# Block 2's mixer in another order: attention heads between the projections, the compressed branch added later, the output product input tile by input tile

## The chip, the cores and the metric

One core of one Trainium2 chip runs the whole program. The metric is device microseconds of one execution; the time before is the median of three runs. TensorE is called PE here, VectorE DVE, ScalarE ACT, GpSimd POOL, and SyncE (which issues the DMAs) SP. TensorE's granted clock has two levels here, 1.0 (2.4 GHz) and 0.5 (1.2 GHz).

## What is computed

Two layers of a first transformer block and then two layers of a second one, on 256 tokens of width 1024, in float32. The change lies in the mixer of the second block, which runs once per layer:

```python
proj = h @ w_in                 # fox q,k,v,f; nsa q, three key/value pairs, gates; dilated q,k,v
log_f = log_sigmoid(ff + b_forget)
o_fox = fox_attention(...)      # 4 heads, bias from the running sum of log_f
k_cmp = nsa_compress(kc, ...)   # gelu(windows @ w1) @ w2, the same for v
o = gb[..., 0:1] * o_c + gb[..., 1:2] * o_s + gb[..., 2:3] * o_w   # 8 nsa heads: compressed + selected + window
o_dil = dilated_attention(...)  # 4 heads
mix = concatenate([o_fox, o_nsa, o_dil], -1)
return mix @ w_out              # 1024 x 1024
```

With 256 tokens every selected block is taken, so the selected and the window branch are both causal attention, over other keys and values.

## The kernel before, in words

Float32 products are made exact enough by splitting both operands in a high and a low part and adding three products (`product`, L592 to L594). The weights come as a **stream of units** of mostly 128 x 2048 numbers (1 MB). For each unit SP loads `raw` (two slots, L555), ACT copies it to `w_hi` (L565, called *hi* here), DVE subtracts to get `w_lo` (L571, called *lo*). `w_hi` and `w_lo` have four slots (`SPLIT_SLOTS`): hi of unit s waits until the products that read unit s - 4 are done, and the load of unit s waits for lo of unit s - 2. Both engines issue a split at the step that uses the unit three places earlier (`AHEAD = 3`, `split.until`).

Everything in the mixer follows one written list of steps, `STEPS2`. PE (`mixer2_pe`), ACT (`mixer2_act`) and DVE (`mixer2_dve`) walk the same list, each in strict order, and do their part of each step. Steps: `f0` to `f8` are pairs of transposed projections (48 products each, `f8` 24); `va`, `vb` the values by token; `R` rotates (rope) the tiles of an `f`; `ca`, `cmp` the compressing products, `ct` and `c2` what follows them, `SC` and `TC` the compressed branch's scores and its probabilities; `cum` the running sums of the forget gate. 24 attention heads follow (8 selected, 8 window, 4 fox, 4 dilated): `S n` makes the scores of head n, `T n` transposes its probabilities, `V n` or `W n` multiplies them with the values (`W` closes a tile of heads). For a head, DVE scales, adds the bias and takes the row maximum (L900 to L904, *max*), ACT takes the exponential (L909, L911, *exp*), DVE inverts the sums, ACT scales (L931, L933, *norm*), PE transposes (L1487), ACT copies `probs_t` (L1579, *copy*), PE multiplies (L1496, L1497). ACT does norm of head n - 1 right behind exp of head n.

Before, all projections come first (`MIX2_ORDER`), then the 24 heads with little beside them, in rotation S n, T n-2, V n-3, and at last the output product `O`: five units over output tiles, each tile summed over eight input tiles (k). The compressed branch's value product (L1493) opens the bank in which the other two branches add up. After `O`, ACT and DVE must have split the first four units of the feed-forward weights before they go on to the norm (`norm_act_root`, L663 to L667; `post_norm_dve`, L1712).

## Time and profile before

| | us |
|---|---|
| median of 3 runs (lowest, highest) | 2330.72 (2327.86, 2332.34) |
| the profiled execution, its own time | 2333.56 |
| its span from first to last instruction | 2331.7 |
| PE busy, share of the span | 2067.8 (89%) |
| DVE busy | 1464.4 (63%) |
| ACT busy | 1161.9 (50%) |
| mean granted TensorE clock | 0.923 |

Matmuls are pipelined, so a busy PE is not a PE at its peak. Times within the execution are given in microseconds from the span's start. The two mixers of block 2 lie at about 1417 to 1650 (layer 0) and 1870 to 2109 (layer 1).

### The profile page before, as it was taken

The numbers are of one execution on the slowest core, as the hardware profiler recorded it, in microseconds if no ns is written. First come the engines' busy times: TensorE is split into PE (matmuls) and PEld (weight loads), VectorE is DVE, ScalarE is ACT, GpSimd is POOL, SyncE is SP. The second block draws the span as 40 slices with busy tenths as digits, with TensorE's granted clock in tenths as the row PEclk, the third lists the DMA queues.
The fourth block names the chain that finished last, engine by engine and source line by source line (L and its number), as shares of the span: only waits on it lengthen the run. The fifth ranks groups of instructions, "written<-read, shape, count | busy, mean of one in ns | idle before, by whom it ended". The sixth has DMA issues, their size and how long they took to land.

```text
span 2331.7 us, 40004 instructions
## 1 busy us (share of the span) xinstructions
PE 2067.8 (89%) x15496; PEld 1958.7 (84%) x15496; DVE 1464.4 (63%) x2070; ACT 1161.9 (50%) x1812; POOL 149.2 (6%) x167
## 2 busy tenths in 40 slices
PE   6999877879999999878879998888699988996998
PEld 6999867879999999867879997855699987566998
DVE  5665698656655656698656655653597466435963
ACT  5445644444445444744444445445565444555743
POOL 0071000000000001000000001000200000002000
PEclk9999989989999999989989998968899989578999
DMA  5555323345555545333344553501254535012643
GB/s 205 182 168 180 127 100 109 122 161 178 173 171 185 191 156 170 128 112 107 128 170 170 172 180 132 188 22 36 82 208 152 190 110 177 1 54 91 215 137 116
DMA packets 53823, 329.83 MB, mean 141 GB/s; under 512 B 5968, under 2 KB 6736, under 8 KB 28496
## 3 DMA queue, kind: packets, MB, share of 16 engines
q1 hardware_dynamic: 53712, 328.34, 40.7%
q8 instruction: 71, 1.16, 0.2%
q14 instruction: 40, 0.33, 0.0%
HBM read 327.27 MB, written 1.05 MB: 141 GB/s over the span
## 4 chain that ended last, share of the span: by engine, by line
PE 57%; DVE 16%; ACT 11%; DVEq 5%; issue 5%; DMA 4%; POOLq 1%; POOL 1%; ACTq 0%; SPq 0%
PE bank L592 16%; PE bank L594 16%; PE bank L593 16%; DVE w_lo L571 7%; ACT w_hi L565 5%; DMA raw<-in_w 4%; DVE conv L1213 2%; DVEq L1207 2%; DVEq L902 1%; PE bank L1496 1%; PE bank L604 1%; PE bank L606 1%; PE bank L1487 1%; PE bank L613 1%; PE bank L1483 1%
## 5 line engine op out<-in xcount | busy, mean ns | idle before, releaser
L571 DVE TENSOR_TENSOR w_lo<-raw,w_hi 128x2048 fp32r<-128x2048 f32 (+2 forms) x360 | 719.8, 2000 | 437.4 <-ACT w_hi L565 435.2
L592 PE MATMUL bank<-h_hi,w_hi 128*128 128x256 f32 x2704 | 780.9, 289 | 24.1 <-DVE w_lo L571 22.9
L593 PE MATMUL bank<-h_lo,w_hi 128*128 128x256 f32 x2704 | 772.6, 286 | 0.0
L594 PE MATMUL bank<-h_hi,w_lo 128*128 128x256 f32 x2704 | 772.3, 286 | 0.0
L565 ACT ACTIVATE w_hi<-raw 128x2048 fp32r<-128x2048 f32 (+2 forms) x360 | 601.4, 1672 | 223.8 <-DMA raw<-in_w 168.0
L592 PEld LDWEIGHTS bank<-h_hi,w_hi 128*128 128x128 f32 x2704 | 527.7, 195 | 27.7 <-DVE w_lo L571 17.7
L593 PEld LDWEIGHTS bank<-h_lo,w_hi 128*128 128x128 f32 x2704 | 527.4, 195 | 1.1
L594 PEld LDWEIGHTS bank<-h_hi,w_lo 128*128 128x128 f32 x2704 | 526.7, 195 | 0.0
L592 PE MATMUL bank<-hid_hi,w_hi 128*128 128x256 f32 x1056 | 297.5, 282 | 6.5 <-DVE conv L1804 6.5
L593 PE MATMUL bank<-hid_lo,w_hi 128*128 128x256 f32 x1056 | 297.2, 281 | 0.0
L594 PE MATMUL bank<-hid_hi,w_lo 128*128 128x256 f32 x1056 | 297.1, 281 | 0.0
L592 PEld LDWEIGHTS bank<-hid_hi,w_hi 128*128 128x128 f32 x1056 | 200.4, 190 | 6.9 <-issue 6.9
L593 PEld LDWEIGHTS bank<-hid_lo,w_hi 128*128 128x128 f32 x1056 | 200.4, 190 | 0.0
L594 PEld LDWEIGHTS bank<-hid_hi,w_lo 128*128 128x128 f32 x1056 | 200.3, 190 | 0.0
L786 ACT ACTIVATE scaled<-scaled 128x256 f32<-128x256 f32 x88 | 36.8, 418 | 264.0 <-DVE scaled L822 264.0
L715 POOL TENSOR_TENSOR acc<-sq 128x256 f32<-128x256 f32 x15 | 12.8, 855 | 1594.7 <-ACT sq L708 1594.5
L1213 DVE SCALAR_TENSOR_TENSOR conv<-glu,vec,conv 128x256 f32<-128x256 f32 x240 | 107.0, 481 | 10.5 <-issue 0.9
L708 ACT ACTIVATE sq<-x 128x256 f32<-128x256 f32 (+1 forms) x88 | 36.3, 413 | 143.3 <-DVE x L852 95.6
L822 DVE TENSOR_TENSOR scaled<-bank,rinv 128x512 f32<-128x512 f32 x88 | 60.7, 689 | 66.6 <-PE bank L594 41.5
L604 PE MATMUL bank<-h_hi,w_hi 128*128 128x256 f32 x192 | 55.9, 322 | 50.2 <-DVE w_lo L571 20.4
L909 ACT ACTIVATE probs<-probs,row 128x128 f32<-128x128 f32 x64 | 25.7, 401 | 137.0 <-DVE row L904 136.8
L627 PE MATMUL bank<-h_hi,w_hi 128*128 128x256 f32 x224 | 66.1, 295 | 29.0 <-DVE h_lo L682 29.0
(347 smaller groups left out, 3272.6 us busy)
## 6 DMA issues: line engine op xcount, KB each, us to landing
raw<-in_w SPq DMA_DIRECT2D x196, 1024.0 KB, 4.8
raw<-in_w SPq DMA_DIRECT2D x96, 704.0 KB, 4.0
raw<-in_w SPq DMA_DIRECT2D x52, 768.0 KB, 4.1
raw<-in_w SPq DMA_DIRECT2D x12, 512.0 KB, 3.5
raw<-in_w SPq DMA_DIRECT2D x4, 576.0 KB, 3.7
x<-in_x SPq DMA_DIRECT2D x1, 1024.0 KB, 4.9
out<-x SPq DMA_DIRECT2D x4, 256.0 KB, 2.4
const<-in_const SPq DMA_DIRECT2D x1, 548.0 KB, 5.5
```

The costliest lines, as they stand in the source:

```text
L565: act.activation(w_hi[:, s % SPLIT_SLOTS, 0:n], raw[:, s % RAW_SLOTS, 0:n], ACT.Copy).then_inc(stream.hi_ready.sem, 1)
L571: dve.tensor_tensor(w_lo[:, s % SPLIT_SLOTS, 0:n], raw[:, s % RAW_SLOTS, 0:n], w_hi[:, s % SPLIT_SLOTS, 0:n].bitcast(F32), ALU.subtract).t ...
L592: pe.matmul(out, hi, x_hi, start=start, stop=False)
L593: pe.matmul(out, hi, x_lo, start=False, stop=False)
L594: return pe.matmul(out, lo, x_hi, start=False, stop=stop)
L604: pe.matmul(out, w_hi[:, s % SPLIT_SLOTS, at], h_hi[:, k], start=k == 0 and half == 0, stop=False, skip_group_check=half == 1)
L627: pe.matmul(out, w_hi[:, s % SPLIT_SLOTS, at], h_hi[:, k], start=k == 0 and half == 0, stop=False, skip_group_check=skip)
L708: act.activation(sq[:, parity], src, ACT.Square).then_inc(nm.sq_ready.sem, 1)
L786: act.activation(scaled[:, parity, 0:T], scaled[:, parity, 0:T], ACT.Silu).then_inc(silu_ready.sem, 1)
L822: dve.tensor_tensor(halves(scaled[:, parity]), halves(bank[:, :]), by_r(2), ALU.mult).then_inc(work.freed["v"].sem, 1)
L1207: dve.drain()
L1213: last = dve.scalar_tensor_tensor(conv[:, t], glu[:, t, j:j + T], w, conv[:, t], ALU.mult, ALU.add)
```

## The change

`MIX2_ORDER` and `MIX2_FILL` go. In their place stand nine first steps and a table of what is laid beside which head step. The projections that the first heads need come first; the others, the compressing products and the compressed branch lie between heads 0 and 14. The last key pair is rotated in the second step of the list rather than later. The compressed branch no longer opens the heads' bank: sixteen selected and window heads are copied to `scr` (ACT), and two new steps `J` (one per two tiles) multiply the compressed values, add them to `scr` (DVE) and split the sum. The output product is cut by input tile: six new steps `K`, one input tile each into all eight output tiles (24 products), lie between heads 16 and 23, and the four `O` steps at the end bring the last two input tiles (12 products each). So all four output units stay in the four split slots from the first `K` to the end. The series for log(1 + e) is cut in pieces of three operations, laid into head steps 5 to 10.

```diff
-MIX2_ORDER = [("f", 0), ("f", 1), ("f", 2), ("R", 0), ("f", 3), ("R", 1), ("f", 8), ("R", 2), ("va", 0), ("R", 3),
+MIX2_FIRST = [("f", 1), ("f", 2), ("f", 3), ("R", 1), ("f", 0), ("R", 3), ("R", 2), ("vb", 0), ("vb", 1)]
+MIX2_BESIDE = {0: [("R", 0)], 1: [("f", 8)], 3: [("va", 0)], 4: [("va", 1)], 5: [("ca", 0), ("cmp", 0)], 6: [("f", 4)],
+               7: [("ca", 1), ("cmp", 1)], 8: [("f", 5), ("ct", 0)], 9: [("c2", 0)], 10: [("SC", 0), ("f", 6)], 11: [("cum", 0)],
+               12: [("TC", 0), ("f", 7)], 13: [("cum", 1), ("R", 6)], 14: [("R", 7), ("J", 0)], 16: [("K", 0)], 17: [("K", 1)],
+               19: [("J", 1)], 20: [("K", 2)], 22: [("K", 3)], 24: [("K", 4)], 26: [("K", 5)]}
...
         if n - 3 >= 0:
             s.append(values(n - 3))
-        if fill:
-            s.append(fill.pop(0))
-    return s + [("O", i) for i in range(5)]
+        s += MIX2_BESIDE.get(n, [])
+    return s + [("O", i) for i in range(4)]
...
-O2_UNITS = [(0, 1), (2, 3), (4, 5), (6,), (7,)]
+O2_UNITS = [(0, 1), (2, 3), (4, 5), (6, 7)]
...
+UNIT_ORDER2 = [g for g in STEPS2 if g[0] in ("f", "va", "vb", "ca", "cmp", "O")]
...
# mixer2_pe
+                if g == ("K", 0):
+                    weights_ready(pe, at2 + UNIT_OF2["O", 3])
...
-                    if what == "sel" and e == 0:
-                        pe.wait_ge(*own_ready(l, 1))
-                        pe.matmul(out[:, 0:T], v_tile(tile), p_cmp_t[:], start=True, stop=False, skip_group_check=True)
...
+                elif kind == "J":
+                    pe.wait_ge(*own_ready(l, 1))
+                    for half in range(2):
+                        last = pe.matmul(out[:, half * T:half * T + T], v_tile(2 * i + half), p_cmp_t[:], start=True, stop=True)
+                elif kind in ("K", "O"):
+                    if kind == "K" or i == 0:
+                        pe.wait_ge(*o2_split(l, O_NEEDS[i if kind == "K" else KT - 1]))
+                    for t in range(KT) if kind == "K" else O2_UNITS[i]:
+                        for j in [i] if kind == "K" else [KT - 2, KT - 1]:
...
# mixer2_act, mixer2_dve
+                if g == ("K", 0):
+                    split.until(at2 + UNIT_OF2["O", 3])
...
# mixer2_act
+                elif kind == "W" and i < NSA_LAST:
+                    act.activation(scr[:, HEADS2[i][1]], out[:, 0:T], ACT.Copy).then_inc(work.freed_sem(g), 1)
...
+                elif kind == "J":
+                    act.wait_ge(*joined(l, i + 1))
+                    act.activation(o2_hi[:, 2 + 2 * i:4 + 2 * i], scr[:, 2 * i:2 * i + 2], ACT.Copy).then_inc(o2_hi_ready.sem, 1)
...
# mixer2_dve
+                    if 5 <= i <= 10:
+                        for _ in range(3):
+                            next(forget, None)
...
+                elif kind == "J":
+                    pair = scr[:, 2 * i:2 * i + 2]
...
+                    dve.tensor_tensor(pair, pair, halves(out[:, :]), ALU.add).then_inc(work.freed_sem(g), 1)
+                    dve.drain().then_inc(joined.sem, 1)
+                    dve.wait_ge(*o2_hi_ready(l, SPLIT_AT[g]))
+                    dve.tensor_tensor(o2_lo[:, 2 + 2 * i:4 + 2 * i], pair, o2_hi[:, 2 + 2 * i:4 + 2 * i].bitcast(F32),
+                                      ALU.subtract).then_inc(o2_split.sem, 1)
```

How this moves instructions, at three places. **ACT, where the first keys of the compressed branch are gathered into `win`.** Before, this stands among the splits of the projections, ahead of every head (`win` the gathered windows, `w_hi` a split):

```order
L565 ACTIVATE w_hi<-raw 128x2048 [waits group_done_2,raw_full1]
L1543 ACTIVATE win<-feat 64x8x15 [waits rotated,win_cleared]
L1543 ACTIVATE win<-feat 64x8x15 x15
L565 ACTIVATE w_hi<-raw 128x2048 [waits group_done_2,raw_full0]
L1547 ACTIVATE win_hi<-win 128x1120 [waits win_made]
L565 ACTIVATE w_hi<-raw 128x2048 [waits group_done_2,raw_full1]
```

Now (L1582 is the gates' sigmoid, L917 and L919 exp, L1568 the gathering, L939 and L941 norm, L573 hi):

```order
L1582 ACTIVATE gates<-gates 128x48 [waits gate_sums]
L917 ACT_TABLE_LOAD
L917 ACTIVATE probs,row<-probs,row 128x128 [waits max2_ready]
L919 ACTIVATE probs,row<-probs,row 128x256
L1568 ACTIVATE win<-feat 64x8x15 [waits rotated,win_cleared]
L1568 ACTIVATE win<-feat 64x8x15 x15
L917 ACTIVATE probs,row<-probs,row 128x128 [waits max2_ready]
L919 ACTIVATE probs,row<-probs,row 128x256
L939 ACTIVATE probs<-probs,row 128x128 [waits sums2_ready]
L941 ACTIVATE probs<-probs,row 128x256
L573 ACTIVATE w_hi<-raw 128x2048 [waits group_done_2,raw_full1]
```

The sixteen copies now stand between exp of head 0 and exp of head 1.

**DVE, in the middle of the projections.** Before, splits follow each other with only evacuations between them (`feat` an evacuated projection):

```order
L571 TENSOR_TENSOR w_lo<-raw,w_hi 128x2048 [waits hi_ready]
L1601 TENSOR_TENSOR feat<-bank,rinv 128x512 [waits group_done_2]
L571 TENSOR_TENSOR w_lo<-raw,w_hi 128x2048 [waits hi_ready] x5
L1601 TENSOR_TENSOR feat<-bank,rinv 128x512 [waits group_done_2]
L1647 COPY h_rep<-h 128x128 [waits freed_by_scalar_2]
```

Now, from the split in step 6 to those in step 7 (L908 to L912 max, L1205 three pieces of the series, L931 and L934 the inverted sums):

```order
L579 TENSOR_TENSOR w_lo<-raw,w_hi 128x2048 [waits hi_ready]
L1643 TENSOR_TENSOR feat<-bank,rinv 128x512 [waits group_done_2]
L908 SCALAR_TENSOR_TENSOR probs<-bank,const 128x384 [waits group_done_2]
L911 TENSOR_REDUCE row<-probs 128x1
L912 TENSOR_REDUCE row<-probs 128x1
L1205 SCALAR_TENSOR_TENSOR decay<-decay 4x256 x3
L931 RECIPROCAL row<-row 128x2 [waits exp2_ready]
L934 TENSOR_TENSOR row<-row,gates 128x2
L579 TENSOR_TENSOR w_lo<-raw,w_hi 128x2048 [waits hi_ready] x2
```

Each split, which waits for ACT's hi, now stands ahead of the next head's max, for which ACT's exp waits.

**ACT, at the first `K`.** Now (L1603 copy, L573 hi of the last output unit, then exp of head 17):

```order
L941 ACTIVATE probs<-probs,row 128x256
L1603 ACTIVATE probs_t<-bank 128x384 [waits group_done_2]
L573 ACTIVATE w_hi<-raw 128x2048 [waits group_done_2,raw_full0]
L917 ACTIVATE probs,row<-probs,row 128x128 [waits max2_ready]
L919 ACTIVATE probs,row<-probs,row 128x256
L939 ACTIVATE probs<-probs,row 128x128 [waits sums2_ready]
```

The last output unit is split at the step whose products need it.

## Rows read from the trace of the kernel before

**Rows 1.** Timeline, ACT: root of the mixer's norm (L665), layers 0 and 1 (start, us, what).

```profile
1432.13 0.48 ACT L665 ACTIVATE rinv<-bank,const 128x258 f32<-128x258 f32 x1 [6.68 <-PE bank L658]
...
1885.55 0.48 ACT L665 ACTIVATE rinv<-bank,const 128x258 f32<-128x258 f32 x1 [7.31 <-PE bank L658]
```

**Rows 2.** Timeline, DVE: first norm operation behind each mixer, layers 0 and 1.

```profile
1650.06 1.46 DVE L1712 TENSOR_TENSOR scr<-scr,std 128x512 f32<-128x512 f32 x2
...
2109.24 1.46 DVE L1712 TENSOR_TENSOR scr<-scr,std 128x512 f32<-128x512 f32 x2
```

**Rows 3.** Windows: stretch, length, busy of PE, PEld, DVE, ACT, POOL; clock, DMA.

```profile
1432.00:1520.00 88.00, 75.64 (x535) 70.80 (x535) 54.85 (x62) 41.58 (x48) 0.00 (x0) 0.96 0.47 163
...
1531.00:1618.00 87.00, 73.55 (x275) 42.26 (x274) 38.14 (x126) 50.69 (x172) 0.00 (x0) 0.74 0.00 1
1618.00:1642.00 24.00, 23.40 (x195) 22.99 (x194) 7.46 (x5) 12.38 (x20) 6.22 (x6) 0.99 0.39 132
...
1981.00:2077.00 96.00, 89.68 (x278) 51.33 (x276) 39.71 (x131) 51.68 (x176) 0.00 (x0) 0.58 0.00 1
```

**Rows 4.** Timeline, ACT then DVE: one unit's hi and lo, layer 0.

```profile
1484.85 1.91 ACT L565 ACTIVATE w_hi<-raw 128x2048 fp32r<-128x2048 f32 x1 [9.36 <-DMA raw<-in_w]
...
1486.79 2.29 DVE L571 TENSOR_TENSOR w_lo<-raw,w_hi 128x2048 fp32r<-128x2048 f32 x1 [3.95 <-ACT w_hi L565]
```

**Rows 5.** The page's DMA issues: count, size, us to landing.

```profile
raw<-in_w SPq DMA_DIRECT2D x196, 1024.0 KB, 4.8
```

**Rows 6.** Timeline of all engines: one head's chain at clock 1.0, layer 0.

```profile
1577.64 0.56 DVE L900 SCALAR_TENSOR_TENSOR probs<-bank,const 128x384 f32<-128x384 f32 x1 [2.00 <-PE bank L1483]
...
1578.94 0.40 ACT L909 ACTIVATE probs<-probs,row 128x128 f32<-128x128 f32 x1 [1.52 <-DVE row L904]
...
1579.83 0.39 ACT L931 ACTIVATE probs<-probs,row 128x128 f32<-128x128 f32 x1
...
1580.52 0.47 ACT L1579 ACTIVATE probs_t<-bank 128x384 f32<-128x384 f32 x1
...
1581.04 0.55 PE L1487 MATMUL bank<-const,probs 128*128 128x128 f32 x3 [1.38 <-ACT probs_t L1579]
```

**Rows 7.** Timeline: rotation of one tile (DVE), gathering of the windows, their split.

```profile
1438.91 0.43 DVE L1610 TENSOR_TENSOR sq<-bank,sin 128x256 f32<-128x256 f32 x1
...
1440.26 5.77 ACT L1543 ACTIVATE win<-feat 64x120 f32<-64x120 f32 x16 [4.39 <-DVE feat L1613]
...
1452.96 1.28 DVE L1618 TENSOR_TENSOR win<-win,vec 128x512 f32<-128x512 f32 x2
...
1454.28 1.14 ACT L1547 ACTIVATE win_hi<-win 128x1120 fp32r<-128x1120 f32 x1 [6.31 <-DVE win L1618]
...
1455.45 1.32 DVE L1621 TENSOR_TENSOR win_lo<-win,win_hi 128x1120 fp32r<-128x1120 f32 x1 [1.21 <-ACT win_hi L1547]
```

**Rows 8.** Timeline, DVE: forget gate's evacuation, then the series: reciprocal and seven steps.

```profile
1459.46 0.41 DVE L1624 TENSOR_TENSOR decay<-bank,rinv 4x256 f32<-4x256 f32 x1
...
1468.62 1.74 DVE L1183 RECIPROCAL decay<-decay 4x256 f32<-4x256 f32 x1
...
1472.16 3.34 DVE L1192 SCALAR_TENSOR_TENSOR decay<-decay 4x256 f32<-4x256 f32 x7
```

**Rows 9.** Timeline, DVE: compressed branch's softmax from its scores to the next max.

```profile
1524.03 0.49 DVE L1661 SCALAR_TENSOR_TENSOR p_cmp<-bank,const 128x128 f32<-128x128 f32 x2 [0.56 <-PE bank L1465]
...
1528.33 0.55 DVE L900 SCALAR_TENSOR_TENSOR probs<-bank,const 128x384 f32<-128x384 f32 x1
```

**Rows 10.** Timeline, PE: products of 512 columns after a wait, layer 0.

```profile
1450.95 0.53 PE L641 MATMUL bank<-w_hi,h_hi 128*128 128x512 f32 x1 [2.23 <-DVE feat L1601]
...
1454.69 0.40 PE L641 MATMUL bank<-w_hi,h_hi 128*128 128x512 f32 x1
1454.92 0.40 PE L642 MATMUL bank<-w_hi,h_lo 128*128 128x512 f32 x1
```

**Rows 11.** Timeline, ACT: hi of the last feed-forward unit behind the mixer, layer 0.

```profile
1645.82 1.91 ACT L565 ACTIVATE w_hi<-raw 128x2048 fp32r<-128x2048 f32 x1 [2.95 <-DMA raw<-in_w]
```

More of the change, by code:

```diff
@@ L1488, in mixer2_pe @@
                 elif kind in ("V", "W"):
-                    what, tile, e = HEADS2[i]
-                    nsa = what in ("sel", "win")
-                    if what == "sel" and e == 0:
-                        pe.wait_ge(*own_ready(l, 1))
-                        pe.matmul(out[:, 0:T], v_tile(tile), p_cmp_t[:], start=True, stop=False, skip_group_check=True)
+                    what, _, e = HEADS2[i]
                     values = head2(i)[3]
                     into = out[64 * e:64 * e + 64, 0:T]
-                    pe.matmul(into, values[0], probs_t2[:, i % 2, 0:T], start=not nsa, stop=False, skip_group_check=nsa)
+                    more = what == "win"
@@ L1497, in mixer2_pe @@
+                    pe.matmul(into, values[0], probs_t2[:, i % 2, 0:T], start=not more, stop=False, skip_group_check=more)
                     last = pe.matmul(into[:, P:T], values[1], probs_t2[:, i % 2, T:T + P], start=False, stop=True,
[L1498 to L1505 removed]
+                                     skip_group_check=more)
+                elif kind == "J":
[7 more added lines that the diff above has]
+                        for j in [i] if kind == "K" else [KT - 2, KT - 1]:
+                            k, half, s = O_ORDER[j], t % 2, at2 + UNIT_OF2["O", t // 2]
+                            at = slice((half * KT + k) * P, (half * KT + k + 1) * P)
+                            into, hi, lo = banks[t // 2][:, half * T:half * T + T], w_hi[:, s % SPLIT_SLOTS, at], w_lo[:, s % SPLIT_SLOTS, at]
+                            skip = half == 1
+                            pe.matmul(into, hi, o2_hi[:, k], start=j == 0 and half == 0, stop=False, skip_group_check=skip)
+                            pe.matmul(into, hi, o2_lo[:, k], start=False, stop=False, skip_group_check=skip)
+                            last = pe.matmul(into, lo, o2_hi[:, k], start=False, stop=j == KT - 1, skip_group_check=skip)
@@ L1550, in mixer2_act @@
                     if i == 0:
+                        act.wait_ge(*win_made(l, 1))
+                        act.activation(win_hi[:], win[:], ACT.Copy).then_inc(win_hi_ready.sem, 1)
                         act.wait_ge(*forget_abs(l, 1))
@@ L1590, in mixer2_dve, with forget_steps @@
             work, at2 = work2, LAYER2_AT[l]
+            def forget_steps():
+                dve.wait_ge(*forget_exp(l, 1))
+                yield from log1p_steps(dve, decay[:, 2], decay[:, 4], decay[:, 1], decay[:, 3])
+                dve.scalar_tensor_tensor(decay[:, 1], decay[:, 0], 0.0, decay[:, 4], ALU.min, ALU.subtract)
+                dve.memset(decay[:, 2], 0.0)
+                dve.drain()
+                yield
+                dve.tensor_tensor_scan(decay[:, 3], decay[:, 1], decay[:, 2], 0.0, ALU.add, ALU.add).then_inc(decay_summed.sem, 1)
+            forget = forget_steps()
             dve.memset(k_cmp[:], 0.0)
@@ L1598, in mixer2_dve @@
                     split.until(at2 + UNIT_OF2[g] + AHEAD)
+                if g == ("K", 0):
+                    split.until(at2 + UNIT_OF2["O", 3])
                 if kind == "f" and i < 8:
```

111 lines of the change are left out of this document (54 added, 57 removed).

## The prediction

> **What bounds the kernel now.** First the timeline at the two ends of block 2's mixer: from ACT's root of the mixer's norm [rows 1] to DVE's first norm operation behind it [rows 2] layer 0 takes 1650.06 - 1432.13 = 217.9 us and layer 1 2109.24 - 1885.55 = 223.7, together 441.6. Nothing outside is touched. Then the windows [rows 3]. The projections last 88 us with PE busy for 75.6; what stops PE there is the weight stream, as ACT's 9.36 us wait for a load shows [rows 4]. The heads last 87 us in layer 0 and 96 in layer 1, at mean clocks of 0.74 and 0.58, while DVE has 38 us of work and ACT 51. The output product takes 24 us. So three stages stand one behind the other, each leaving other engines idle.
>
> How much could be won? A product of 256 columns costs 24 / 195 = 0.12 us at clock 1.0 [rows 3], one of 512 columns 0.23 [rows 10], one of 288 then some 0.135. 8.5 units of `f` are 8.5 x 48 x 0.12 = 49 us, `va` 11, `vb` 6.5, the compressing products 96 x 0.12 = 11.5, the output 23. A head costs PE 89.7 / 24 = 3.7 us at clock 0.58, so about 2.2 at 1.0: 52. With 7 for the rest PE needs 160 us of a layer's 218 or 224. An order that kept PE busy would win up to 60 us a layer. My forecast is that almost nothing of it arrives, since ACT and DVE walk the same list in strict order.
>
> **What the new order costs: a ring of ACT and DVE.** Beside a head a unit's split is now part of one chain. One head at clock 1.0 [rows 6]: max to exp 1.3 us, exp 0.9, norm 0.7, copy to T 0.5. A split: hi 1.94 until lo starts, lo 2.2 until DVE's next operation [rows 4]. In each step ACT does exp, norm, copy, then hi; DVE's lo waits for this hi, the next max stands behind lo, the next exp behind this max. So hi, lo, max, exp, norm, copy add up instead of overlapping, and PE's T waits for the copy. I laid the steps of layer 0 out with these durations, in the clock of the old trace:
>
> - To the first max: f3 5.8, f0 5.8, three rotations 2.1, `vb` 6.5 from 1431.9: 1452.1. The hi of `va`'s second unit needs the slot that `vb` uses until then: 1.94 + 2.2 and 0.25 for the gates. Max of head 0 at 1456.5.
> - To T1: max 1.2, rotating one tile 1.35, the sixteen copies into `win` 5.8 [rows 7], exp and norm 1.6, hi and lo 4.1, the forget gate's four operations of 0.41 with drains 1.75 [rows 8], adding positions 1.2 [rows 7], max 1.3, exp and norm 1.6, copy 0.5. That is 20.4: T1 at 1477. PE has work for some 7 us of it. These operations were hidden behind projections before; their cover is gone.
> - Steps 3 and 4: T1 and V0 at low clock 1.6, `va0` 5.5 and 1.7 more for the clock (below), 1485.8; S4, T2, V1 2.1, `va1` 5.5: 1493.5. `win`'s split (1.1 and 1.3, [rows 7]) and head 4 fit beside `va1`.
> - The hi of f4 needs `va1`'s slot. 1.94 + 2.2 + 1.2, first pieces of the series with the reciprocal 2.65 [rows 8], sums 0.45, norm 0.7, copy 0.4: 1503.1, 9.6 for this step.
> - Steps 5 to 8, by the same sums with the series at 1.4 a step ([rows 8], 3.34 / 7 a piece) and an evacuation of 0.6 where there is one: 10.7, 9.0, 10.4, 9.8. T8 can go at 1543.1. PE's own work in these steps is 7.9, 7.9, 7.9 and 8.5.
> - Steps 9 and 10: the compressed softmax, 4.3 us on DVE [rows 9], then lo, evacuation, max, exp, norm, copy: 1557.3.
> - From here PE counts: f7 until 1565, then DVE again (`cum`, two rotations, `J0`'s sum and split 2.3, max): T14 and V13 end at 1582.2.
> - `K0` needs the last output unit, whose split is issued in this very step behind exp, norm and copy: 1.94 + 2.2, start at 1587.1, a wait of 4.9 for PE.
> - Six `K` of 2.9, the last heads, `J1` and the waits for copies: 1630.0.
> - The end. Four `O` of 1.45. Feed-forward unit 0 takes the slot of the first `O`, free at 1631.5 instead of units being freed over 23 us. Evacuation 1.3, hi 1.9, lo 2.3, a load of 4.8 for unit 2 [rows 5], and unit 3 lands at 1646.3: its load overlaps unit 2's, for which I add 1.2. Its hi and lo end at 1650.5. Before, the same last unit came in at 1645.82 [rows 11] and the norm followed at 1650.06. So of the 17 us of output product that moved beside the heads nothing is left: the last split comes at the same time.
>
> Sum: 1650.5 - 1432.1 = 218.4 a layer, the same in both, as no long light stretch decides it. The extra work (sixteen copies of 0.4 to `scr`, `J`, table loads around the gelu) hides in ACT's waits for max, except where counted.
>
> **The clock.** After a wait of 2.23 us PE ran nine products at 0.42 apiece instead of 0.23 [rows 10]: 1.7 us lost. The clock in a long run of heads was between 0.58 and 0.74 [rows 3]. My layout has three waits of PE above 2.23 us whose successors lie on the path (`J0` 3.0, T14 2.7, `K0` 4.9); at 1.7 each that is 5.1 a layer. The lower bound is nothing, the upper one the whole stretch from `K0` to `O` at the low clock: 12 us of light matmuls doubled and 1.9 for each of six `K`, together 22 a layer. I take 5.1, nearest to the short wait of rows 10. The Trainium skill, "TensorE: Matmul & The Clock Gate", section "HAM oscillation — how this bites in real kernels", describes a kernel whose clock falls at every wait between bursts of products. By it each `K` would start low; that is the upper bound and a rival below. The trace so far bears it out in part only: the heads' clock lies between the two levels.
>
> So 2 x (218.4 + 5.1) - 441.6 = **+5.4 us**. Against the profiled execution's own 2333.56 that is 2339.0; that execution lies 2.8 above the median of 2330.7, so 2336.1 as a median. About 0.2%, 4.7 us, is what a measurement of this kernel can tell from no change; the forecast stands just beyond. An error of 5 us a layer in a layout of some 200 operations is likely, so its own range is 2326 to 2350.
>
> **Rivals.**
> - *The interleaving pays (faster).* The ring's place is steps 5 to 8, 39.9 us by my sum where PE needs 32.2. If hand-overs overlap better (ACT's hi done while DVE is still at max, since raw data are there early), PE sets the pace there: -7.7 a layer, and with fewer waits the clock stays up: -5.1. 2 x -12.8 gives 2310.5. For it: DVE has 38 us and ACT 51 of work in 87 us of heads, so there is room. Against: both orders are strict, lo waits for hi and max for lo. It decides if a step with a unit takes less than 8 us.
> - *The clock stays low from the first `K` on (much slower).* +17 a layer over the forecast: 2370. For it: the 96 us of heads at 0.58. Against: dense products raised the clock after 3.7 us [rows 10], and a `K` brings 2.9 to 5.8 us of them.
> - *The change doesn't do what it says.* Moving the output product is worth 17 us only if the norm waits for PE. It waits for the fourth feed-forward split. If nothing else changes and the clock holds, 2 x 218.4 - 441.6 = -4.8: 2325.9, hardly told from no change.
>
> **How the numbers follow.** Forecast 0.50, of it 0.20 within 0.2% and 0.30 slower; interleaving pays 0.24, faster; low clock 0.16, slower; no effect with a held clock 0.10, 0.07 of it within 0.2% and 0.03 faster. Faster 0.27, same 0.27, slower 0.46. The range takes in the faster rival with the 10 us that 5 a layer make below it, and the low clock up to 2366: 2300 to 2366.
>
> **What would show it.** Right: PE waits near 10 us before T0 and before T1, with sixteen copies to `win` between the exps of heads 0 and 1; steps 5 to 8 of 9 to 11 us whose waits end with copy, max or lo; a wait before the first `K` that ends with lo; the feed-forward's fourth hi waiting for its load again, and 218 to 228 us from root to norm in both layers. Wrong: steps with a unit of under 8 us, the first `K` at once, a root-to-norm time of 205 us or less, or PE at 0.5 throughout the `K` steps.

## The result, and the profile after

The changed kernel took 2347.9 us (median of 6 runs, 2347.53 to 2358.80), the kernel before 2333.05 (6 runs, 2327.86 to 2341.77): a ratio of 1.0070 with a 95% interval of 1.0043 to 1.0096. It is slower, by 14.9 us in the medians; 5.4 had been forecast.

First the two ends of the mixer, which answer to [rows 1, 2]. Timeline of ACT and DVE, changed kernel, both layers:

```profile
1431.81 0.48 ACT L673 ACTIVATE rinv<-bank,const 128x258 f32<-128x258 f32 x1 [6.70 <-PE bank L666]
...
1661.07 0.69 DVE L1760 TENSOR_TENSOR scr<-scr,std 128x512 f32<-128x512 f32 x1 [0.15 <-ACT std L675]
...
1896.01 0.48 ACT L673 ACTIVATE rinv<-bank,const 128x258 f32<-128x258 f32 x1 [6.93 <-PE bank L666]
...
2125.63 0.69 DVE L1760 TENSOR_TENSOR scr<-scr,std 128x512 f32<-128x512 f32 x1
```

Root to norm: 1661.07 - 1431.81 = 229.3 and 2125.63 - 1896.01 = 229.6, together 458.9, where the kernel before had 441.6. In these profiles the mixers lost 17.3 us and the rest of the program, which is the same code, was 3 us shorter in this execution; the spans differ by 2345.9 - 2331.7 = 14.2.

To see where the time went I cut the mixer at moments that both kernels have: ACT's copies of the transposed probabilities of heads 14, 15 and 23. The windows are (1) root to the copy of head 14, (2) to the copy of head 15, where the first `K` lies in the changed kernel, (3) to the copy of head 23, (4) to the norm. Columns: the window in us; its length and the busy us of PE, weight loads, DVE, ACT, POOL; PEclk, the granted clock; DMA share and GB/s. Before, layer 0 and then layer 1:

```profile
1432.13:1587.11 154.98, 134.48 (x749) 106.69 (x748) 91.93 (x176) 77.59 (x169) 0.00 (x0) 0.86 0.28 96
1587.11:1590.19 3.08, 2.29 (x12) 1.29 (x11) 1.50 (x5) 2.05 (x8) 0.00 (x0) 1.00 0.00 0
1590.19:1615.98 25.79, 21.06 (x72) 11.82 (x72) 8.86 (x29) 15.12 (x51) 0.00 (x0) 0.65 0.00 0
1615.98:1650.06 34.08, 26.16 (x204) 24.34 (x204) 12.05 (x8) 17.81 (x27) 6.22 (x6) 0.90 0.45 155
...
1885.55:2046.09 160.54, 143.97 (x749) 110.58 (x748) 92.67 (x178) 77.71 (x170) 0.00 (x0) 0.80 0.27 93
2046.09:2048.21 2.12, 1.60 (x10) 1.11 (x11) 0.57 (x3) 2.05 (x9) 0.00 (x0) 1.00 0.00 0
2048.21:2075.79 27.58, 25.55 (x76) 14.06 (x74) 9.02 (x29) 15.13 (x51) 0.00 (x0) 0.51 0.00 0
2075.79:2109.24 33.45, 25.47 (x204) 24.09 (x204) 12.05 (x8) 17.82 (x27) 6.19 (x6) 0.91 0.45 158
```

The same four windows of the changed kernel, layer 0 (layer 1 has 154.8, 13.0, 37.3 and 24.6):

```profile
1431.81:1586.53 154.72, 123.95 (x739) 101.97 (x739) 91.79 (x175) 81.61 (x174) 0.00 (x0) 0.86 0.30 106
1586.53:1599.53 13.00, 9.27 (x54) 7.74 (x53) 3.53 (x5) 3.85 (x10) 0.00 (x0) 0.70 0.24 82
1599.53:1636.65 37.12, 30.36 (x165) 22.41 (x164) 10.19 (x30) 15.73 (x52) 0.00 (x0) 0.86 0.00 1
1636.65:1661.07 24.42, 12.09 (x84) 10.47 (x84) 10.14 (x6) 15.82 (x25) 9.80 (x6) 0.75 0.36 122
```

What is to be seen: window 1, with the first heads laid between projections, is even with before in layer 0 (154.7 against 155.0) and 5.8 us shorter in layer 1. (In run 6 below, which has the old order there, the two layers took 157.1 and 154.9, so the 5.8 are no fixed gain.) Windows 2 and 3 cost 50.1 us against 28.9 and 29.7, some 21 us a layer more. Five of the six `K` lie in them: 120 products, 14.4 us at the 0.12 us that one takes at clock 1.0. `J` 1 and the split of the last output unit lie there too; run 1 parts them from the `K`. Window 4 has lost 120 of its 204 matmuls but gives only 9.7 and 8.9 us back.

Now windows 2 and 3 from near. Timeline of the first `K` and what stands behind it, changed kernel, layer 0:

```profile
1586.90 1.90 ACT L573 ACTIVATE w_hi<-raw 128x2048 fp32r<-128x2048 f32 x1
1588.83 2.29 DVE L579 TENSOR_TENSOR w_lo<-raw,w_hi 128x2048 fp32r<-128x2048 f32 x1 [4.03 <-ACT w_hi L573]
1591.22 0.55 PE L1531 MATMUL bank<-o_hi,w_hi 128*128 128x256 f32 x1 [3.73 <-issue]
1591.57 0.41 PE L1532 MATMUL bank<-o_lo,w_hi 128*128 128x256 f32 x1
...
1597.94 0.40 ACT L917 ACTIVATE probs<-probs,row 128x128 f32<-128x128 f32 x1 [9.15 <-DVE row L912]
...
1618.36 0.90 PE L1509 MATMUL bank<-const,probs 128*128 128x128 f32 x3 [1.49 <-ACT probs_t L1603]
...
1626.42 0.40 ACT L917 ACTIVATE probs<-probs,row 128x128 f32<-128x128 f32 x1 [5.27 <-DVE row L912]
...
1629.21 0.90 PE L1509 MATMUL bank<-const,probs 128*128 128x128 f32 x3 [2.92 <-ACT probs_t L1603]
...
1631.52 0.58 PE L1531 MATMUL bank<-o_hi,w_hi 128*128 128x256 f32 x1
1631.89 0.42 PE L1532 MATMUL bank<-o_lo,w_hi 128*128 128x256 f32 x1
```

PE waits 3.73 us for the last output unit's split (its low part ends at 1591.12) and begins its `K` with products of 0.41. Head 17's scores are queued behind this `K`, so ACT has nothing to do for 9.15 us. It goes on as a see-saw: while PE does a `K`, ACT and DVE run dry (5.27 us before the exponential of head 23); then PE waits for their chain (1.49, 2.92), and what follows these two waits, heads and the next `K`, begins at the low clock (three transposes 0.90 instead of 0.55, products 0.41 to 0.42 instead of 0.28). A wait of 1.39 us at 1605.20 was followed by transposes of 0.55, so not every wait in this stretch lowered the clock.

And the end. Timeline of ACT, POOL and PE, changed kernel, layer 0:

```profile
1642.50 0.39 ACT L716 ACTIVATE sq<-bank 128x256 f32<-128x256 f32 x1 [4.02 <-PE bank L1533]
...
1653.06 1.91 ACT L573 ACTIVATE w_hi<-raw 128x2048 fp32r<-128x2048 f32 x1 [2.80 <-DMA raw<-in_w]
1654.88 0.36 ACT L716 ACTIVATE sq<-bank 128x256 f32<-128x256 f32 x1
...
1655.50 0.38 ACT L716 ACTIVATE sq<-bank 128x256 f32<-128x256 f32 x1
...
1655.38 2.49 POOL L727 TENSOR_TENSOR acc<-acc,sq 128x256 f32<-128x256 f32 x1 [2.29 <-ACT sq L716]
...
1657.93 0.80 PE L660 MATMUL bank<-acc,const 128*128 128x256 f32 x1 [11.27 <-POOL acc L727]
```

The last two squares (1654.88 and 1655.50) stand on ACT behind hi of feed-forward unit 2, which waits for its load; so the sum of squares, PE's statistic and the norm are late too. The fourth unit's split ends at 1660.91, at the same time as this chain.

### The profile page after: what moved, and what is told of

It is laid out like the page before. It is cut to its first block, busy times and chain, and to the rows that moved or that the text cites. A ratio compares the mean times of both kernels' runs of the same rounds, so it can differ in the third digit from the quotient of the medians.

```text
span 2345.9 us, 40025 instructions
## 1 busy us (share of the span) xinstructions
PE 2033.4 (87%) x15496; PEld 1944.9 (83%) x15496; DVE 1467.2 (63%) x2068; ACT 1170.9 (50%) x1820; POOL 156.2 (7%) x167
## 3 DMA queue, kind: packets, MB, share of 16 engines
q1 hardware_dynamic: 53424, 328.34, 40.1%
## 4 chain that ended last, share of the span: by engine, by line
PE 55%; DVE 15%; ACT 12%; DVEq 6%; issue 6%; DMA 4%; POOLq 1%; POOL 1%; ACTq 0%; SPq 0%
PE bank L600 15%; PE bank L601 15%; PE bank L602 15%; DVE w_lo L579 6%; ACT w_hi L573 5%; DMA raw<-in_w 3%; DVEq L910 3%; DVE conv L1234 2%; DVEq L1228 2%; PE bank L612 1%; PE bank L614 1%; PE bank L621 1%; ACT probs L919 1%; PE bank L1515 1%; ACT probs L917 1%
## 5 line engine op out<-in xcount | busy, mean ns | idle before, releaser
L579 DVE TENSOR_TENSOR w_lo<-raw,w_hi 128x2048 fp32r<-128x2048 f32 (+3 forms) x358 | 720.3, 2013 | 446.5 <-ACT w_hi L573 444.3
L600 PE MATMUL bank<-h_hi,w_hi 128*128 128x256 f32 x2704 | 783.2, 290 | 17.5 <-DVE w_lo L579 16.2
L573 ACT ACTIVATE w_hi<-raw 128x2048 fp32r<-128x2048 f32 (+3 forms) x358 | 600.6, 1680 | 182.1 <-DMA raw<-in_w 121.9
L600 PEld LDWEIGHTS bank<-h_hi,w_hi 128*128 128x128 f32 x2704 | 529.1, 196 | 21.6 <-DVE w_lo L579 17.2
L917 ACT ACTIVATE probs<-probs,row 128x128 f32<-128x128 f32 x64 | 25.6, 401 | 181.7 <-DVE row L912 181.6
L1234 DVE SCALAR_TENSOR_TENSOR conv<-glu,vec,conv 128x256 f32<-128x256 f32 x240 | 107.1, 481 | 10.5 <-issue 0.9
L612 PE MATMUL bank<-h_hi,w_hi 128*128 128x256 f32 x192 | 55.4, 321 | 50.1 <-DVE w_lo L579 20.4
L612 PEld LDWEIGHTS bank<-h_hi,w_hi 128*128 128x128 f32 x192 | 43.4, 226 | 51.8 <-issue 35.6
```

The costliest lines, as they stand in the source:

```text
L573: act.activation(w_hi[:, s % SPLIT_SLOTS, 0:n], raw[:, s % RAW_SLOTS, 0:n], ACT.Copy).then_inc(stream.hi_ready.sem, 1)
L579: dve.tensor_tensor(w_lo[:, s % SPLIT_SLOTS, 0:n], raw[:, s % RAW_SLOTS, 0:n], w_hi[:, s % SPLIT_SLOTS, 0:n].bitcast(F32), ALU.subtract).t ...
L600: pe.matmul(out, hi, x_hi, start=start, stop=False)
L612: pe.matmul(out, w_hi[:, s % SPLIT_SLOTS, at], h_hi[:, k], start=k == 0 and half == 0, stop=False, skip_group_check=half == 1)
L917: act.activation(probs[:, parity, 0:P], probs[:, parity, 0:P], ACT.Exp, bias=row[:, 8 * parity:8 * parity + 1], accum_out=row[:, 8 * parit ...
L1234: last = dve.scalar_tensor_tensor(conv[:, t], glu[:, t, j:j + T], w, conv[:, t], ALU.mult, ALU.add)
```

## The experiments

Twelve runs followed, in three sessions on three chips (1 to 4, 5 to 8, 9 to 12); each ratio is to the kernel before in the same session, where that took 2341.5, 2338.5 and 2337.0 us. Root to norm is read from the timeline of one profiled execution.

| kernel | ratio (95% interval) | root to norm, layer 0 and 1 | sum |
|---|---|---|---|
| before | 1 | 217.9, 223.7 | 441.6 |
| changed | 1.0070 (1.0043 to 1.0096) | 229.3, 229.6 | 458.9 |
| 8 changed, again | 1.0072 (1.0054 to 1.0090) | 230.6, 234.1 | 464.7 |
| 1 `K` behind the heads | 1.0080 (1.0067 to 1.0093) | 232.1, 233.9 | 466.0 |
| 2 heads apart from projections | 1.0107 (1.0093 to 1.0122) | 236.8, 236.6 | 473.4 |
| 3 low part behind the next max | 1.0027 (1.0013 to 1.0041) | 229.1, 226.7 | 455.8 |
| 4 last output unit split earlier | 1.0048 (1.0034 to 1.0061) | 230.5, 231.1 | 461.6 |
| 5 changed, other end | 1.0000 (0.9990 to 1.0010) | 224.2, 224.0 | 448.2 |
| 6 before, other end | 0.9954 (0.9936 to 0.9971) | 213.7, 211.8 | 425.5 |
| 7 `K` in halves | 1.0003 (0.9993 to 1.0012) | 223.2, 224.2 | 447.5 |
| 9 = 5 + 7 | 0.9990 (0.9974 to 1.0006) | 218.0, 218.6 | 436.6 |
| 10 = 9, last unit split later | 0.9985 (0.9967 to 1.0003) | 218.0, 219.0 | 437.0 |
| 11 = 10 + 3 | 0.9946 (0.9927 to 0.9965) | 214.4, 215.2 | 429.5 |
| 12 = 11, window copies first | 0.9935 (0.9913 to 0.9958) | 212.3, 211.8 | 424.1 |

The changed kernel ran again beside runs 5 to 7:

> The changed kernel as it is, for comparison on the same chip as the three others. Every theory: ratio to the kernel before 1.004 to 1.010, root to norm 229 us in both layers.

The ratio came out as expected; layer 1's mixer took 234.1 us in this profile, so one mixer can differ by 4.5 us between two profiles of the same kernel, and small differences of the sums prove little.

### One part of the change undone: 1 and 2

Run 1 puts the six `K` behind the last head and leaves the split of the last output unit at its place:

```diff
-               12: [("TC", 0), ("f", 7)], 13: [("cum", 1), ("R", 6)], 14: [("R", 7), ("J", 0)], 16: [("K", 0)], 17: [("K", 1)],
-               19: [("J", 1)], 20: [("K", 2)], 22: [("K", 3)], 24: [("K", 4)], 26: [("K", 5)]}
+               12: [("TC", 0), ("f", 7)], 13: [("cum", 1), ("R", 6)], 14: [("R", 7), ("J", 0)],
+               19: [("J", 1)], 26: [("K", n) for n in range(6)]}
...
# mixer2_act, mixer2_dve
-                if g == ("K", 0):
+                if g == ("S", 17):
                     split.until(at2 + UNIT_OF2["O", 3])
```

> All six K groups (the output product by input tiles) are taken from beside heads 16 to 23 and put behind the last head, in front of O; the split of the last output unit stays at its place. Theory 'nothing of the product is hidden': in the changed kernel the stretch from the first K to O took 51 us with PE busy for 44; without K the eight heads need 26 to 30 us at low clock, and six K in a row 17.4 plus 1.7 for the clock, together 45 to 49, and the 4.1 us wait for the last split lies under heads: 5 to 15 us faster than the changed kernel, 2333 to 2343. Rival 'the K are hidden beside heads and the loss is elsewhere': all 17.4 us come on top in each layer, 20 to 35 us slower, 2368 to 2383.

Measured 1.0080, not to be told from the changed kernel's 1.0070 and 1.0072, as the intervals overlap. Root to norm is 232.1 and 233.9: 2.8 and 4.3 us a layer longer than in the changed kernel's first profile, but 1.5 longer and 0.2 shorter than in its second. Both expectations missed. The windows of this kernel, layer 0, from the copy of head 14 on:

```profile
1590.10:1597.49 7.39, 6.42 (x19) 3.46 (x17) 4.21 (x8) 3.86 (x10) 0.00 (x0) 0.50 0.21 52
1597.49:1628.75 31.26, 27.20 (x76) 15.05 (x76) 9.41 (x29) 15.84 (x53) 0.00 (x0) 0.50 0.05 22
1628.75:1667.31 38.56, 25.93 (x204) 24.45 (x204) 10.15 (x6) 15.83 (x25) 9.81 (x6) 0.85 0.24 76
```

Without `K` the heads run at 0.50 throughout, and still windows 2 and 3 take 38.7 us instead of 50.1. So the five `K` cost 11.5 there and save 14.1 in window 4: only about 3 us of them were hidden (between 0.1 and 4.0 by the other layer and the second profile).

The same windows show that `K` is not the whole loss. With none in them, windows 2 and 3 of this kernel take 38.7 and 39.0 us, and those of the kernel before 28.9 and 29.7: nine to ten of the 21 us have another cause. In layer 0 they come at two places: 7.4 us lie between the copies of heads 14 and 15 instead of 3.1, and 7.6 between those of heads 17 and 18 instead of 2.0. Timeline of ACT, run 1, layer 0:

```profile
1590.47 1.90 ACT L573 ACTIVATE w_hi<-raw 128x2048 fp32r<-128x2048 f32 x1
1595.90 0.40 ACT L917 ACTIVATE probs<-probs,row 128x128 f32<-128x128 f32 x1 [3.53 <-DVE row L912]
...
1608.41 0.63 ACT L1610 ACTIVATE o_hi<-scr 128x512 fp32r<-128x512 f32 x1 [3.00 <-DVEq L1748]
1610.97 0.40 ACT L917 ACTIVATE probs<-probs,row 128x128 f32<-128x128 f32 x1 [1.93 <-DVE row L912]
```

At the first, the last output unit's split stands on DVE ahead of head 17's max; the kernel before splits its last output units behind the heads (1618.38 and 1625.40). At the second, `J` 1 stands there: DVE adds, ACT takes the high part (L1610), DVE the low part, and only then comes the max of head 20. The kernel before has no `J`. That these two make up the rest is read from the rows; no run moved `J`, and the lower clock (0.50 against 0.65 and 0.51 in window 3 of the kernel before) is not parted from them.

Run 2 does all projections and the compressed branch first and keeps the `K` beside heads 16 to 23:

```diff
-MIX2_FIRST = [("f", 1), ("f", 2), ("f", 3), ("R", 1), ("f", 0), ("R", 3), ("R", 2), ("vb", 0), ("vb", 1)]
-MIX2_BESIDE = {0: [("R", 0)], 1: [("f", 8)], 3: [("va", 0)], 4: [("va", 1)], 5: [("ca", 0), ("cmp", 0)], 6: [("f", 4)],
-               7: [("ca", 1), ("cmp", 1)], 8: [("f", 5), ("ct", 0)], 9: [("c2", 0)], 10: [("SC", 0), ("f", 6)], 11: [("cum", 0)],
-               12: [("TC", 0), ("f", 7)], 13: [("cum", 1), ("R", 6)], 14: [("R", 7), ("J", 0)], 16: [("K", 0)], 17: [("K", 1)],
+MIX2_FIRST = [("f", 1), ("f", 2), ("f", 3), ("R", 1), ("f", 0), ("R", 3), ("R", 2), ("vb", 0), ("vb", 1), ("R", 0),
+              ("f", 8), ("va", 0), ("va", 1), ("ca", 0), ("cmp", 0), ("f", 4), ("ca", 1), ("cmp", 1), ("f", 5), ("ct", 0),
+              ("f", 6), ("c2", 0), ("f", 7), ("SC", 0)]
+MIX2_BESIDE = {1: [("TC", 0)], 11: [("cum", 0)], 13: [("cum", 1), ("R", 6)], 14: [("R", 7), ("J", 0)], 16: [("K", 0)], 17: [("K", 1)],
```

> Interleaving of heads and projections is undone, the K groups stay beside heads 16 to 23. Theory 'the ring of ACT and DVE through heads and splits is what costs': projections 88 us as before, then heads 0 to 15 at 3.6 us plus 5, the stretch of K 51, the end 19: 221 a layer against 229.5 of the changed kernel, so 15 to 20 us faster than it, 2328 to 2333, even with the kernel before. Rival 'the loss is in the stretch of K and the end (clock, and K ahead of the next head on PE's queue)': the interleaving then had already paid for itself, and this is as slow as the changed kernel or slower, 2345 to 2360.

The rival held: 1.0107, slower than the changed kernel. Window 1 took 160.0 and 160.2 us, at a clock of 0.77, against 154.7. Interleaving is worth 5.3 us a layer against this order, and so it isn't what made the change slower. My theory that the ring of ACT and DVE eats more than the interleaving gives fell here.

### The ring and the wait before the first `K`: 3 and 4

Run 3 changes DVE's order only:

```diff
-                if g in UNIT_OF2:
+                if g in UNIT_OF2 and STEPS2.index(g) < STEPS2.index(("S", 0)):
                     split.until(at2 + UNIT_OF2[g] + AHEAD)
+                elif g in UNIT_OF2 and kind != "O":
+                    late.append(at2 + UNIT_OF2[g] + AHEAD)
...
                     softmax_dve_max(dve, work, l, g, ATTN_SCALE, bias, probs2, row2, i % 3, max2_ready)
+                    while late:
+                        split.until(late.pop(0))
```

> On DVE the low part of a unit's split is issued behind the next head's max instead of in front of it; ACT and PE keep their order. Theory 'ring': lo (2.2 us) leaves the chain max, exp, norm, copy in up to eight steps, so 1 to 2 us a step, 8 to 16 a layer less where nothing else is late; half of it, about 12 us in both layers, is expected: 2332 to 2340, and steps with a unit last under 9 us. Rival 'clock and PE set the pace of these steps': no change, 2345 to 2350.

The low part is in the chain: head 8 was copied 106.0 us after the root instead of 115.2, 9 us earlier. By head 14 3.1 were left, and in layer 0 the last of it went in window 3, which took 40.1 us at a clock of 0.79 (37.1 at 0.86 in the changed kernel). The ratio is lower by 0.0045 (10 us), with an interval below both of the changed kernel's; the two mixers are shorter by only 3. The chain is shown, what it is worth at the end is not. Run 11, where `K` is already mended, gives a cleaner answer: 3.6 and 3.9 us a layer against run 10, and a ratio lower by 0.0039.

Run 4 issues the split of the last output unit earlier:

```diff
-                if g == ("K", 0):
+                if g == ("R", 7):
                     split.until(at2 + UNIT_OF2["O", 3])
```

> The split of the last output unit is issued three groups earlier on ACT and DVE (at the rotation R7 of step 14) instead of at the first K. Theory 'the first K waits for this split': PE's wait of 4.1 us before K0 goes, and the 1.7 us of low clock behind it, less what the split now holds up in step 14 (2 us): 3 to 4 a layer, 2340 to 2343. Rival 'another wait takes its place' (the split pushes back the copies and the next max by what it saves): no change, 2346 to 2350.

The ratio is lower than that of the unchanged order (1.0048 against 1.0072), but the intervals overlap, and the mixers are not shorter than in the changed kernel's first profile. What is to be seen is that another wait takes the place: windows 1 to 2 end at 168.8 us after the root instead of 167.7, and the copies of heads 12 and 13 are now 11.8 us apart instead of 6.7. Run 10 (on top of runs 5 and 7, below) moved the same split backwards, behind head 17's softmax, and let the first two half groups do without it:

```diff
-               12: [("TC", 0), ("f", 7)], 13: [("cum", 1), ("R", 6)], 14: [("R", 7), ("J", 0)], 16: [("K", 0)], 17: [("K", 1)],
-               18: [("K", 2)], 19: [("J", 1), ("K", 3)], 20: [("K", 4)], 21: [("K", 5)], 22: [("K", 6)], 23: [("K", 7)], 24: [("K", 8)],
+               12: [("TC", 0), ("f", 7)], 13: [("cum", 1), ("R", 6)], 14: [("R", 7), ("J", 0)], 16: [("K", 0)], 17: [("K", 2)],
+               18: [("K", 1)], 19: [("J", 1), ("K", 3)], 20: [("K", 4)], 21: [("K", 5)], 22: [("K", 6)], 23: [("K", 7)], 24: [("K", 8)],
...
-                if g == ("K", 0):
-                    weights_ready(pe, at2 + UNIT_OF2["O", 3])
+                if g in (("K", 0), ("K", 1)):
+                    weights_ready(pe, at2 + UNIT_OF2["O", 2 + i])
...
-                if g == ("K", 0):
+                if g == ("V", 14):
                     split.until(at2 + UNIT_OF2["O", 3])
```

> As the run before, and the last output unit's split goes behind head 17's softmax: the first two halves need only units 0 and 1, the half that needs unit 3 comes two steps later. Theory 'between the copies of heads 14 and 15 the first K waits 3.7 us for that split, and head 17's max stands behind its low part': the 11.6 us between these two copies become 6 to 8, 3 to 5 us a layer, ratio lower by 0.003 to 0.004. Rival 'the split costs its 4 us in this chain of ACT and DVE wherever it stands' (as when it was moved forward): ratio lower by less than 0.001.

Window 2 fell from 11.6 to 8.0 us and window 3 rose from 30.8 to 34.8; root to norm stayed. The 4.2 us of this split on ACT and DVE were not hidden at any of the three places that were tried.

### `K` in halves: 7

```diff
-               19: [("J", 1)], 20: [("K", 2)], 22: [("K", 3)], 24: [("K", 4)], 26: [("K", 5)]}
+               18: [("K", 2)], 19: [("J", 1), ("K", 3)], 20: [("K", 4)], 21: [("K", 5)], 22: [("K", 6)], 23: [("K", 7)], 24: [("K", 8)],
+               25: [("K", 9)], 26: [("K", 10), ("K", 11)]}
...
-                        pe.wait_ge(*o2_split(l, O_NEEDS[i if kind == "K" else KT - 1]))
-                    for t in range(KT) if kind == "K" else O2_UNITS[i]:
-                        for j in [i] if kind == "K" else [KT - 2, KT - 1]:
+                        pe.wait_ge(*o2_split(l, O_NEEDS[i // 2 if kind == "K" else KT - 1]))
+                    for t in range(4 * (i % 2), 4 * (i % 2) + 4) if kind == "K" else O2_UNITS[i]:
+                        for j in [i // 2] if kind == "K" else [KT - 2, KT - 1]:
```

> Each K group (24 products, 2.9 us) is cut into two of four output tiles each, one in every step from 16 to 26 instead of one in every other step. Theory 'a K in front of the next head's S stops ACT and DVE, and their chain then stops PE': ACT's waits of 9.2 and 5.3 us for the next max shrink by 1.5 at each of six places, and PE waits less for the copies: 3 to 6 us a layer, 2336 to 2342. Rival 'PE alone sets the pace in this stretch (44 of 51 us busy)': the same work in another order, 2346 to 2350.

The ratio fell from 1.0072 to 1.0003, and a mixer takes 223.2 and 224.2 us: 5 to 6 less than in the changed kernel's first profile, 7 to 10 less than in the one of the same session. Windows 2 and 3 of layer 0:

```profile
1586.50:1598.07 11.57, 7.83 (x40) 6.08 (x39) 3.54 (x5) 3.86 (x9) 0.00 (x0) 0.66 0.28 92
1598.07:1628.82 30.75, 26.60 (x165) 19.80 (x165) 10.27 (x30) 15.78 (x52) 0.00 (x0) 1.00 0.00 1
```

Window 3 holds as many matmuls as before the cut (165), in 30.75 us instead of 37.12, and its clock is 1.00 instead of 0.86. It is as short as in run 1, which has no `K` there (31.26 at 0.50). So in this window the product is now hidden in full, at a clock of 1.00 where the heads without it had 0.50. Which share belongs to the clock and which to the waits can't be parted, since each brings the other: PE's busy time fell by 3.8 and its idle time by 2.6 us. Three of the twelve halves fall into window 4, one more than before the cut, and it grew by 1.8.

### The end: 5 and 6

Both runs evacuate the output product before splitting further feed-forward weights, and put units 2 and 3 behind the norm (run 6 lets the splits of units 0 and 1 stand where PE is still busy):

```diff
-                if g in UNIT_OF2:
+                if g in UNIT_OF2 and kind != "O":
                     split.until(at2 + UNIT_OF2[g] + AHEAD)
...
-                split.until(LAYER2_AT[l] + FFN2_AT + FFN_AHEAD - 1)
+                split.until(LAYER2_AT[l] + FFN2_AT + 1)
                 norm_act_root(act, work2, n2, l, 1, std)
                 raw_of_new(act, l, 1)
+                split.until(LAYER2_AT[l] + FFN2_AT + FFN_AHEAD - 1)
```

> The changed kernel with another order at its end: ACT evacuates all four O groups before it splits feed-forward weights, units 0 and 1 are split ahead of the norm's root, units 2 and 3 behind the residual's new tiles. Theory 'the end is a chain on ACT: the last evacuation stands behind the split of feed-forward unit 2, which waits for its load': evacuations end at 5.6 us after the first one begins instead of 13.7, two splits (4.2 us) and the table load follow, norm at 1654 instead of 1661 in layer 0: 6 to 7 us a layer, 12 to 14 in all, 2334 to 2336. Rival 'POOL's sums or the low clock of the norm's products set the end': less than 2 us a layer, 2344 to 2348.

> The same order at the end, put into the kernel before. Theory 'there the norm waits for nothing but the fourth split, as PE has its statistic at 1643.3': norm at 1644.6 instead of 1650.1, 5 us a layer: 10 us faster than the kernel before, ratio 0.996. Rival 'the splits that are put off come too late for the feed-forward and what is won is given back': 0 to 3 us faster, ratio 0.999 to 1.000.

In run 5 window 4 fell from 24.4 to 18.7 us in both layers, the ratio by 0.0072. The chain behind it, layer 0:

```profile
1645.96 0.39 ACT L716 ACTIVATE sq<-bank 128x256 f32<-128x256 f32 x1 [4.01 <-PE bank L1533]
...
1651.84 0.38 ACT L716 ACTIVATE sq<-bank 128x256 f32<-128x256 f32 x1
...
1652.03 0.73 POOL L727 TENSOR_TENSOR acc<-acc,sq 128x256 f32<-128x256 f32 x1 [0.22 <-issue]
```

The last square comes 5.9 us after the first, not 13. Run 6 is faster than the kernel before, 0.9954: from the copy of head 23 to the norm 27.2 and 28.0 us instead of 34.1 and 33.5. There the norm waited for the fourth split, as read from [rows 11]: PE's statistic was done at 1643.25, that split's low part at 1650.05, and the norm began at 1650.06. (The run moved the third split too, so the two aren't parted.) The two windows 4 shrank by 12.3 us in sum, the ratio says 10.8 (0.46% of 2338.5), so little of what was put off behind the norm came back later.

### All together: 9, 11, 12

> The halved K groups and the new order at the end together. Theory 'two separate places (the stretch beside heads 16 to 23, and ACT's chain behind it)': the gains add: ratio to the kernel before 1.0072 - 0.0069 - 0.0072 = 0.993. Rival 'one gives back what the other wins, since both end at the same load of feed-forward weights': 0.997 to 1.000.

In the mixers the gains of 5 and 7 add up: 458.9 - 10.7 - 11.4 = 436.8, measured 436.6 (that close by luck, as one mixer differs by up to 4.5 us between profiles). The ratio of 0.9990 shows less than 0.993 and lies in the rival's range; the half-widths are 0.0016, and the rest of the program was longer in this run (layer 0's feed-forward part 235.7 us against 233.5 and 233.6). That part isn't settled.

> As the run before, and in the steps with units DVE issues the low part behind the next head's max. Alone this brought heads 0 to 8 forward by 8 to 9 us and lost 5 of it by head 14. Theory 'ring': 3 to 5 us a layer stay, ratio lower by 0.003 to 0.004. Rival 'what is won is lost again in the steps of the compressed softmax': no change within 0.001.

> As the run before, and the rotation of the compressed branch's key and value tile, and with it the sixteen copies into its windows on ACT (5.8 us), come ahead of head 0, beside the projections. Theory 'these copies stand between the softmaxes of heads 0 and 1 and PE waits for them': first copy of head 0 4 to 6 us earlier, 4 us a layer, ratio lower by 0.003. Rival 'the forget gate and the splits then set the same moment': less than 0.001.

```diff
-MIX2_FIRST = [("f", 1), ("f", 2), ("f", 3), ("R", 1), ("f", 0), ("R", 3), ("R", 2), ("vb", 0), ("vb", 1)]
-MIX2_BESIDE = {0: [("R", 0)], 1: [("f", 8)],
+MIX2_FIRST = [("f", 1), ("f", 2), ("f", 3), ("R", 1), ("f", 0), ("R", 0), ("R", 3), ("R", 2), ("vb", 0), ("vb", 1)]
+MIX2_BESIDE = {1: [("f", 8)],
```

For run 11 see above. Run 12 gave 2.1 and 3.3 us a layer more, at a ratio lower by 0.0011, inside the intervals; the first copy came only 1.7 us earlier (38.4 us after the root), so most of the 5.8 us was hidden in other waits. With 0.9935 (2321.6 us against 2337.0) it beats the kernel before and the changed one. But run 6, the old order with the better end, has 0.9954 with an overlapping interval, and 425.5 in its mixers where run 12 has 424.1. With the same end, the mended new order can't be told from the old one.

## Why the prediction was right, and where its sum was off

**The sign and the reason in one sentence** were right: nothing of the 17 us that moved beside the heads is left at the norm. The size was not: +5.4 forecast, +14.9 measured, 17.3 in the mixers. The 2347.9 us lie inside the forecast's own 2326 to 2350 us, but 5 us a layer about 2336.1 reach only to 2346.1; and 229.3 and 229.6 us from root to norm lie just outside the 218 to 228 that were to show it right. That the range holds the result is in part its width.

**The hand layout of the first 111 us** held within 0.6 us. Hi of the steps with units was laid at 1503.1 and at 1533.3 and came at 1503.64 and 1533.62; the copies of heads 3 to 7 are 10.3, 9.2, 10.4 and 9.3 us apart where 10.7, 9.0, 10.4 and 9.8 stood; T8 was laid at 1543.1:

```profile
1466.91 0.87 PE L1509 MATMUL bank<-const,probs 128*128 128x128 f32 x3 [8.30 <-ACT probs L941]
...
1477.24 0.90 PE L1509 MATMUL bank<-const,probs 128*128 128x128 f32 x3 [7.88 <-ACT probs_t L1603]
...
1503.64 1.90 ACT L573 ACTIVATE w_hi<-raw 128x2048 fp32r<-128x2048 f32 x1
...
1533.62 1.90 ACT L573 ACTIVATE w_hi<-raw 128x2048 fp32r<-128x2048 f32 x1
...
1543.05 0.47 PE L1509 MATMUL bank<-const,probs 128*128 128x128 f32 x1 [0.96 <-ACT probs_t L1603]
```

PE's waits before T0 and T1 are 8.30 and 7.88 us ("near 10"). The faster rival needed steps under 8 us, and there is none.

**The step that failed is the term for the clock**: "three waits of PE above 2.23 us whose successors lie on the path ... at 1.7 each that is 5.1 a layer". All three waits came, with 2.40, 2.50 and 3.73 us instead of 3.0, 2.7 and 4.9. Behind T14's and `K0`'s PE ran at the low clock; behind `J0`'s it did not (four products in 1.13 us, where `J` 1 in run 1 took 2.07 at 0.50). So one of the three was priced for nothing, and the low clock came at places that the term doesn't have. Measured against the layout of layer 0, 10.9 us came on top of the 218.4, in two places.
- The compressed branch: T10 was laid at 1557.3 and came at 1561.16. `SC`, sixteen small products that I had counted with "7 for the rest", ran at a clock of 0.50 for 3.4 us, then `f6`, at a mean of 0.71, took 7.9 instead of 5.8; DVE waited for both. Carried on, `K0` began 4.1 late. The last line is `J0`.

```profile
1545.36 0.42 PE L1487 MATMUL bank<-k_cmp,feat 128*128 128x32 f32 x1
...
1549.02 0.49 DVE L1695 SCALAR_TENSOR_TENSOR p_cmp<-bank,const 128x128 f32<-128x128 f32 x2 [2.88 <-PE bank L1487]
...
1556.84 0.69 DVE L1643 TENSOR_TENSOR feat<-bank,rinv 128x512 f32<-128x512 f32 x1 [1.24 <-PE bank L602]
...
1578.44 1.13 PE L1521 MATMUL bank<-p_cmp_t,v_own 128*128 128x256 f32 x4 [2.40 <-ACT probs_t L1603]
```

- From `K0` to the first `O`: laid with 42.9 us, measured 1641.0 - 1591.2 = 49.8 (the first evacuation begins at 1642.50, one `O` of 1.45 behind). That is the see-saw. Of the 42.9, only the six `K` (17.4) were laid out; the other 25.5, heads, `J1` and waits for copies, were one figure, and I had not priced that the clock falls again behind some of these waits, one of them as short as 1.49 us, when the shortest that [rows 10] showed was 2.23. By an estimate from the starts of the rows, the matmuls at low clock took 5.8 us more than they would at full speed (`K0` 1.5, from 1618.36 on 1.5, from 1629.21 on 2.8). Run 7, which changed clock and waits together, has mixers shorter by 6.0 and 5.4 us.

The end was laid with 20.5 us and took 20.1. So 4.1 + 6.9 - 0.4 + 0.3 (the root came earlier) = 10.9 against 5.1: 5.8 too little in layer 0, by the same sum 6.1 in layer 1.

**The reading of the ring as the cause** was half right. It fits that window 1 doesn't gain in layer 0 although PE is busy 10.5 us less there, and runs 3 and 11 show that lo is a link of it. But window 1 doesn't lose either, and run 2 shows that the order without interleaving is worse. The loss lies in windows 2 and 3, about half of it with the `K` and half without (run 1), and in window 4, which gives too little back.

**The rival of the low clock** named the right place and the right mechanism, with too high a price: 17 us a layer over the forecast, where 5.8 and 6.1 came. (By its own terms the sum is 12 + 6 x 1.9 = 23.4 and not 22, so 18.3 over the forecast.) Its condition, each `K` beginning low, held for three of six (first products at 1591.22, 1620.66, 1631.52). The Trainium skill, "TensorE: Matmul & The Clock Gate", section "HAM oscillation — how this bites in real kernels", advises, for a kernel that waits for loads between short bursts, to arrange the loop so that PE stays warm. Run 7 came to a higher clock another way, with smaller pieces spread more evenly (0.86 to 1.00 in window 3).

**The rival of no effect** was wrong for this change, but its sentence "it waits for the fourth feed-forward split" proved right for the kernel before (run 6), and there it was worth 10.8 us, where the whole change lost 14.9.
